# Adding squares on VectorE ahead of their matmuls with ones in a one-layer hybrid decoder step

## The diff under test

After the output block m of a feed-forward's down projection, or of the mixer's output projection, has been squared, VectorE now adds squares before they go to the ones matmul: blocks 0 to 3 are added to one (three additions), blocks 4 and 5 to one (one addition), and blocks 6 and 7 stay single. A feed-forward has five matmuls with ones in place of nine, the mixer's output four in place of eight. The slots of `sq` are now given by a fixed table, and `slot` flushes first if a slot still holds a queued operand; the flushes that kept the queue at three are gone. The squares of the new residual in `boundary` and those of the embedding stage are as before.

```diff
--- before.py
+++ after.py
@@ -703,12 +703,28 @@
             flush(S, n, nxt, cnt, 8)
             rsq(S, n, S.rs, eps1)
 
-        def evac(S, T, m, bank, g, half, pend):
+        def slot(S, k, n, pend, seen, total):
+            q = S.sq.v(k * n, (k + 1) * n, r=True)
+            if any(p.lo == q.lo for p in pend):
+                flush(S, n, pend, seen, total)
+            return q
+
+        def evac(S, T, m, bank, g, half, pend, seen, total):
             n = T.n
-            q = nsq(S, n)
+            at = lambda k: S.sq.v(k * n, (k + 1) * n)
+            q = slot(S, (0, 1, 1, 2, 2, 3, 3, 0)[m], n, pend, seen, total)
             act(q, bank.v(0, n), AF.Square)
             act(raw(S, m, n), bank.v(0, n), AF.Identity, scale=gvec(g, m, half))
-            pend.append(q)
+            if m in (1, 3, 5):
+                k = m // 2
+                tt(S.sq.v(k * n, (k + 1) * n, r=True), at(k), at(k + 1), ALU.add)
+            if m == 3:
+                tt(S.sq.v(0, n, r=True), at(0), at(1), ALU.add)
+                pend.append(S.sq.v(0, n, r=True))
+            if m == 5:
+                pend.append(S.sq.v(2 * n, 3 * n, r=True))
+            if m > 5:
+                pend.append(q)
 
         def unit(S, w, n, lo, bank, hold=True):
             yield pe([xall(S, n), w.all], [bank.v(0, n)])
@@ -757,27 +773,25 @@
                     w = yield from get(S, fB_d[f], 2 * m + half)
                     yield pe([hid(half * 11 + kk) for kk in range(11)] + [w.all] + (pend if half else []), [bk.v(0, n)])
                     if half:
-                        flush(S, n, pend, seen, 9)
+                        flush(S, n, pend, seen, 5)
                     mm(bk.v(0, n), [(w(kk * 128, (kk + 1) * 128), hid(half * 11 + kk)) for kk in range(11)],
                        first=(half == 0), last=(half == 1))
                     release(S)
     
                 def out(m=m, bk=bk):
-                    flush(S, n, pend, seen, 9, 3)
-                    evac(S, T, m, bk, gpost, True, pend)
+                    evac(S, T, m, bk, gpost, True, pend, seen, 5)
                     drop(bk)
                     if m == 4:
-                        flush(S, n, pend, seen, 9, 3)
                         t = ta().v(0, n)
                         act(t, S.rs.v(0, n), AF.Ln)
-                        q = nsq(S, n)
+                        q = slot(S, 1, n, pend, seen, 5)
                         act(q, t, AF.Exp, scale=-2.0, bias=lneps)
                         pend.append(q)
 
                 later(out)
             if fetch is not None:
                 fetch()
-            yield from boundary(S, T, pend, seen, 9, gnext, 0.0)
+            yield from boundary(S, T, pend, seen, 5, gnext, 0.0)
 
         gla_done = [False] * len(tiles)
         conv_done = [[False] * 4 for _ in tiles]
@@ -1091,17 +1105,16 @@
                 w = yield from get(S, wo_d, m // 2, (m % 2) * 1024)
                 bk = yield from hold()
                 yield pe([W.v(0, 8 * n), w.all], [bk.v(0, n)])
-                flush(S, n, pend, seen, 8, 1)
+                flush(S, n, pend, seen, 4, 1)
                 mm(bk.v(0, n), [(w(k * 128, (k + 1) * 128), wv_(S, T, "om", k * n, (k + 1) * n)) for k in ks])
                 release(S)
 
                 def out(m=m, bk=bk):
-                    flush(S, n, pend, seen, 8, 3)
-                    evac(S, T, m, bk, 3, False, pend)
+                    evac(S, T, m, bk, 3, False, pend, seen, 4)
                     drop(bk)
 
                 later(out)
-            yield from boundary(S, T, pend, seen, 8, 4, eps1)
+            yield from boundary(S, T, pend, seen, 4, 4, eps1)
 
         def sample_gla(S, T, sgs, kz_build):
             n, npr = T.n, T.npr
```

## The computation

```python
D_MODEL, SEQ, D_FF = 1024, 2048, 2816      # 8 sequences, 128 sample tokens

def rms_norm(x, g):
    return x * lax.rsqrt(jnp.mean(x * x, axis=-1, keepdims=True) + EPS) * g

def swiglu(x, w_gate, w_up, w_down):
    return (jax.nn.silu(x @ w_gate) * (x @ w_up)) @ w_down

h = x + 0.5 * rms_norm(swiglu(rms_norm(x, ng[0]), f1_gate, f1_up, f1_down), ng[1])
mix, s_new, conv_new = token_mixer(rms_norm(h, ng[2]), ...)   # GLA heads and a short convolution
h = h + rms_norm(mix, ng[3])
h = h + 0.5 * rms_norm(swiglu(rms_norm(h, ng[4]), f2_gate, f2_up, f2_down), ng[5])
gate = jax.nn.sigmoid(rms_norm(h, ng[6]) @ w_ple_gate)
h = h + rms_norm((p @ w_ple_proj) * gate, ng[7])
```

## Baseline

| what | value |
|---|---|
| time, median of 3 runs | 1668.25 us (1667.98 to 1681.82) |
| profiled execution, its own time | 1675.66 us |
| its span (slowest core, core 7) | 1674.0 us |
| spans of the eight cores | 1654.3 to 1674.0 us |
| mean granted clock of core 7 | 0.935 |
| TensorE matmul busy | 1555.8 us, 93% |
| VectorE busy | 678.9 us, 41%, 1349 instructions |
| ScalarE busy | 720.6 us, 43%, 1423 instructions |
| matmuls on `sq` with the ones matrix | 191 for each stream, median duration 321 ns |
| chain of waits | TensorE 79% of the span, ScalarE 6%, VectorE 6% |

### One profiled run, no edit

How to read it: one execution, slowest core, us unless ns; L and a number is a source line. 1 busy time by engine, 2 the same in 40 slices (tenths; PEclk the granted TensorE clock), 3 DMA queues, 4 the chain that set the end, 5 groups by cost and what they waited for, 6 DMA issues and landing times.

```text
span 1674.0 us, 27822 instructions; the slowest of 8 cores (1654.3 to 1674.0 us)
## 1 busy us (share of the span) xinstructions
PE 1555.8 (93%) x9405; PEld 1512.5 (90%) x9405; DVE 678.9 (41%) x1349; ACT 720.6 (43%) x1423; POOL 284.0 (17%) x541
## 2 busy tenths in 40 slices
PE   5999989799997999999989999799999988999995
PEld 4999989799996999989889999699998977999984
DVE  2331264543314743056444312663227543423036
ACT  3112564651237611275573126731247364411256
POOL 2211211022122221111112114121121101111120
PEclk9999989899998999999999999899999975878897
DMA  9865844268657797565448659498665343556551
GB/s 247 246 182 161 249 133 116 76 187 258 182 160 217 226 315 212 163 176 152 126 139 237 186 159 272 139 297 255 188 194 174 113 137 110 149 171 187 170 165 68
DMA packets 94541, 305.40 MB, mean 182 GB/s; under 512 B 10770, under 2 KB 31522, under 8 KB 93636
## 3 DMA queue, kind: packets, MB, share of 16 engines
q0 software_dynamic: 77216, 283.97, 57.9%
q1 hardware_dynamic: 17188, 19.65, 4.0%
HBM read 292.83 MB, written 10.75 MB: 181 GB/s over the span
## 4 chain that ended last, share of the span: by engine, by line
PE 79%; ACT 6%; DVE 6%; issue 5%; DMA 3%; SPq 1%; DVEq 0%; ACTq 0%; POOL 0%; POOLq 0%
PE ps_bank L463 78%; ACT L494 1%; DVE sb_hA L497 1%; DMA sb_wring<-f2b 1%; DVE sb_xnA L497 1%; DVE sb_hB L497 1%; ACT sb_xnB L494 1%; DMA sb_wring<-f1b 1%; SPq L453 1%; ACT sb_xnA L494 1%; DVE sb_xnB L497 1%; DMA sb_wring<-f2a 1%; ACT sb_ta L494 1%; DMA sb_wring<-f1a 1%; ACT sb_sqB L494 1%
## 5 line engine op out<-in xcount | busy, mean ns | idle before, releaser
L463 PE MATMUL ps_bank<-sb_xnA,sb_wring 128*128 128x344 f32 x2208 | 412.7, 335 | 8.4 <-DMA sb_wring<-f2a 3.0
L463 PE MATMUL ps_bank<-sb_xnB,sb_wring 128*128 128x344 f32 x2208 | 398.4, 328 | 4.1 <-DVE sb_WB L502 3.3
L463 PEld LDWEIGHTS ps_bank<-sb_xnA,sb_wring 128*128 128x128 f32 x2208 | 377.3, 201 | 13.9 <-issue 13.4
L463 PEld LDWEIGHTS ps_bank<-sb_xnB,sb_wring 128*128 128x128 f32 x2208 | 367.6, 196 | 6.0 <-issue 5.4
L463 PE MATMUL ps_bank<-sb_WB,sb_wring 128*128 128x344 f32 (+1 forms) x1904 | 342.9, 324 | 6.6 <-DVE sb_WB L1025 5.7
L463 PE MATMUL ps_bank<-sb_WA,sb_wring 128*128 128x344 f32 x1872 | 334.9, 323 | 10.3 <-DVE sb_WA L502 5.0
L463 PEld LDWEIGHTS ps_bank<-sb_WB,sb_wring 128*128 128x128 f32 x1904 | 315.8, 194 | 8.9 <-issue 8.9
L463 PEld LDWEIGHTS ps_bank<-sb_WA,sb_wring 128*128 128x128 f32 x1872 | 304.6, 191 | 14.1 <-issue 14.1
L582 POOL DMA_DIRECT2D sb_wring<-f2a x132 | 69.7, 528 | 376.1 <-PE ps_bank L463 373.2
L582 POOL DMA_DIRECT2D sb_wring<-f1a x132 | 69.7, 534 | 288.9 <-PE ps_bank L463 270.4
L494 ACT ACTIVATE sb_tg0A<-sb_tg0A 128x344 f32<-128x344 f32 x78 | 38.2, 489 | 167.9 <-DVE sb_tg0A L497 167.8
(11 more groups left out here) (194 smaller groups left out, 1561.0 us busy)
## 6 DMA issues: line engine op xcount, KB each, us to landing
sb_wring<-f1a POOLq DMA_DIRECT2D x132, 512.0 KB, 8.9
sb_wring<-f2a POOLq DMA_DIRECT2D x132, 512.0 KB, 5.5
sb_wring<-f1b POOLq DMA_DIRECT2D x48, 704.0 KB, 5.6
sb_wring<-f2b POOLq DMA_DIRECT2D x48, 704.0 KB, 5.4
sb_wring<-wca POOLq DMA_DIRECT2D x24, 512.0 KB, 7.0
sb_wring<-wo POOLq DMA_DIRECT2D x24, 512.0 KB, 5.6
sb_wring<-wpg POOLq DMA_DIRECT2D x24, 512.0 KB, 10.6
sb_wring<-wg POOLq DMA_DIRECT2D x12, 512.0 KB, 6.0
```

What stands on the lines that cost most here:

```text
L463: ins = e.matmul(out.ap, a.ap, b.ap, start=(first and i == 0), stop=(last and i == n_ - 1))
```

## On the chip

The kernel needs nearly the same time, 0.49% less.

| | before | changed |
|---|---|---|
| first comparison, 20 runs of each, median | 1670.88 us | 1666.53 us |
| its ratio | | 0.9951 (0.9931 to 0.9972) |
| second comparison, the changed kernel again, median | 1670.59 us | 1657.48 us |
| its ratio | | 0.9921 (0.9908 to 0.9935) |

What follows compares the result with a forecast made beforehand. The prediction took TensorE, busy 93% of the span, as the bound: 72 matmuls removed save about 12 us, late sums give back 3 us, the new order can shift waits either way; 1659 us, range 1643 to 1676.

Steps and rivals of the forecast that it cites:

- its sum: Whole kernel: about 12 us saved on TensorE, 3 us given back, so 1659 us.
- The range: Whole kernel's time after the change: 1643 to 1676 us.
- the likeliest case (within 1%): Whole kernel's time changes by no more than 1% either way; chance 0.73.
- The price of the matmuls: Feed-forward passes and mixer outputs: 72 ones matmuls at 0.158 us leave TensorE, 11.4 us at full clock.
- stay as they are: Stage ends: the last two squares stay single, so waits there (22.7 us for stream B's squares) don't change.
- sums that come too late for TensorE: After the fourth block: sum of four takes near 1.9 us against a 1.75 us half block; costs 2 to 4 us in all.
- by several microseconds either way: Static order, computed anew for the whole program: can shift waits by several microseconds in either direction.
- The way to the other side: VectorE: additions queue among gate multiplications, hold back evacuations and hidden products; 20 us more waits, about 1677 us.

Runs made afterwards that it cites:

- a third order: Order the builder computed anew for the kernel before with 72 matmuls left out, no additions: 0.9967; before's full work run in that order: 1671.91 us, ratio 1.0017.

## Afterwards

### Why the prediction was right, and where its sum was not

**The change as a whole.** Forecast were 1659 us and 9 us gained. Measured were 1666.5 us, a gain of 8 us (ratio 0.9951), and in a second comparison 1657.5 us, a gain of 13 us (0.9921); the first has cores at a granted clock of 0.94 that set the time in part of its runs. The range and the likeliest case (within 1%) held. That 9 us came so near to 8 is luck: the sum behind it had terms that were off and that offset each other, and without the cores at 0.94 the gain is 13 us.

**The main cause.** The gain of 13 us has two parts of about equal size. One is TensorE's time for the 72 matmuls with ones: with them put back into the changed kernel, same order and additions kept, the ratio to before rose from 0.9921 to 0.9957, so they are worth 6 us there. The other is the order of the work that the builder computed for the new program: with those matmuls put back in rows of four and of two, and all the additions still in it, the kernel is 7 us faster than before (0.9957, 0.9942 to 0.9971).

**The price of the matmuls.** The prediction took 0.158 us each, 11.4 us in all, from the row of weight loads. The price of one is right: four put back in a row took 0.63 us. As time of the kernel it depends on the order: 10 us in before's order, 8 us in a third one, 6 us in the changed kernel's. The intervals are wide enough (about 3 us on each difference) that these three aren't told apart, but 6 us is below 11.4. In the changed kernel's order, leaving the matmuls out took 7.3 us from TensorE's busy time in the mean of the cores and added 2.2 us of idle time. Of the idle time 1.8 us is in waits for ScalarE's squares, nearly all in six new ones, one after each of stream A's feed-forwards. That was the step that the prediction passed over when it held that the waits at the stage ends "stay as they are": they grew from 37.5 us in the kernel before to 39.7 us with the new order and to 41.4 us with the matmuls left out as well (both streams, mean of the cores). That a matmul taken out just ahead of such a wait shortens nothing is inferred from this. Why busy time fell by less than 11.4 us stays open; between two profiled executions with the same matmuls (the changed kernel with full and with short additions) it differs by 2 us.

**The additions.** The prediction charged 2 to 4 us for sums that come too late for TensorE. With the additions cut from 517 to 167 ns, 25 us of VectorE's time, the kernel stood at 0.9923 against 0.9921. The charge should have been zero for their length. Nor do TensorE's waits show the additions themselves: it waited 12.4 us for operands in the squares' buffers that VectorE had written in the kernel before, and 12.0 us in the changed one (mean of the cores). VectorE has room: 43% busy. What 72 more instructions cost beside that was not measured apart.

**The order.** The prediction said that the new order can shift waits "by several microseconds either way" and put zero into the sum. This was the term that was mis-sized: it measured 7 us of gain here. In a third order the same computation as before, with the same matmuls, had the ratio 1.0017 (0.9999 to 1.0036), so with the 72 matmuls in, programs that differ in order, and in additions whose length costs nothing, lie 0.6% apart (0.9957 to 1.0017). Most of the change's part arises in one stage of 223 us, which shrank to 218 us with the matmuls still in: before's order had turned to the second stream where its operand came 2.58 us late, the granted clock fell to 0.66 for 4 us after that gap, and it stayed at the 1.2 GHz level for about 17 us in place of 14 at the stage's start. Over the whole span the new order has no less idle time (121.1 us against 120.8) but a higher mean granted clock (0.959 against 0.954), and TensorE does the same matmuls in 4 us less. So, as far as the traces show, most of the order's part lies in the clock.

**The way to the other side.** Additions that queue among the gate multiplications and hold back evacuations, 20 us in all, did not occur: VectorE's load rose by 36 us (678.9 to 715.1) and shortening the additions gave nothing back.

### What to carry to other kernels

Where TensorE is over 90% busy and a helper matmul only sums over partitions, adding its operands on an engine with room takes the matmul away from TensorE and, here, half to nine tenths of its time from the kernel; the additions' length was free at 43% load. Before reading such a half-per-cent gain as the mechanism's, put the removed work back in the new order: here that showed that half of it came with the new order. Where a program's order is computed, hold the order fixed (charge for what is left out, or emit without charging) in at least one variant of each pair that is compared.

### What the runs showed of the hardware

A gap of 2.6 us in TensorE's work, with 1.47 of 4 us busy, was followed by four microseconds at a granted clock of 0.66 and four at 0.91. At the start of the same stage (1040 to 1060 us) the 1.2 GHz level lasted about 17 us in the kernel before and about 14 us in the changed one, while TensorE was busy for a half to two thirds of the time. The Trainium skill, "TensorE: Matmul & The Clock Gate", section "What's actually happening", says that the low level is the default and that activity lifts it, and that only two levels exist; the trace agrees in that longer stretches stand at 0.50 (1044 to 1060 us) or 1.00 (1056 to 1084 us in the changed kernel), with values between only where the level changes.

Over all variants a core's span went with its mean granted clock at about 0.8 us per 0.001 (a line through all core spans of a kernel: 730 to 840 us per unit of clock), so two cores at 0.94 beside others at 0.956 are worth about 13 us, more than the whole change. A comparison at half a per cent needs the clock of each core beside the time.
